# The first loads and the norm of the row tiles put in another order

**Trace summary.** One profiled execution on the slowest core, in us unless ns is written; L12 is line 12 of the kernel. 1 busy time (PEld: TensorE's weight loads), 2 busy tenths in 40 slices (PEclk: granted clock), 3 DMA queues, 4 the chain that ended last, 5 costly groups with the idle time before them and its releaser, 6 DMA issues.

```text
span 1408.0 us, 26595 instructions; the slowest of 8 cores (1392.4 to 1408.0 us)
## 1 busy us (share of the span) xinstructions
PE 1223.0 (87%) x9590; PEld 677.2 (48%) x9590; DVE 669.1 (48%) x1671; ACT 516.4 (37%) x1059; POOL 166.6 (12%) x170
## 2 busy tenths in 40 slices
PE   1888618999878989979989669989999999999997
PEld 1333313454445776844445444445555445555443
DVE  3335444544625666536749766532332223332355
ACT  4445444333335666534458653321111001111222
POOL 1000011100025665410000000001000000000000
PEclk9999858999987778559999889999999999999999
DMA  9864405200035344628267968546936001962022
GB/s 236 161 136 96 102 21 102 31 1 11 27 69 118 82 107 113 107 64 201 76 177 220 196 191 252 165 98 102 145 62 97 1 1 30 149 116 44 16 119 107
DMA packets 120415, 145.99 MB, mean 104 GB/s; under 512 B 14606, under 2 KB 94750, under 8 KB 120255
## 3 DMA queue, kind: packets, MB, share of 16 engines
q1 hardware_dynamic: 69263, 109.67, 28.1%
q0 software_dynamic: 51024, 34.62, 18.2%
HBM read 160.87 MB, written 19.17 MB: 128 GB/s over the span
## 4 chain that ended last, share of the span: by engine, by line
PE 75%; DMA 9%; DVE 7%; issue 4%; ACT 4%; SPq 0%; DVEq 0%; POOL 0%; ACTq 0%; POOLq 0%
PE ps L403 40%; PE ps L2502 12%; PE ps L404 6%; DMA wsl_m<-w_in 3%; PE ps L1107 3%; DMA qb_qb<-q_d 2%; PE ps L834 2%; PE ps L1722 1%; PE ps L466 1%; PE ps L1431 1%; DMA wk_wk<-w_mk 1%; PE ps L2353 1%; PE ps L1441 1%; DVE Kt_at L2285 1%; DMA u_d<-upad_bu 1%
## 5 line engine op out<-in xcount | busy, mean ns | idle before, releaser
L403 PE MATMUL ps<-hT_m,wsl_m 128*128 128x512 bf16 (+1 forms) x840 | 178.9, 353 | 10.1 <-DMA wsl_m<-w_in 6.5
L2484 ACT ACTIVATE sgf_f<-ps 128x416 f32<-128x416 f32 (+1 forms) x110 | 56.7, 515 | 330.1 <-PE ps L404 330.1
L2493 DVE TENSOR_TENSOR aT_f<-ps,sgf_f 128x416 bf16<-128x416 f32 (+1 forms) x110 | 64.7, 588 | 217.5 <-PE ps L404 217.5
L2502 PE MATMUL ps<-wdn_f,aT_f 128*128 128x512 bf16 (+1 forms) x748 | 162.1, 379 | 3.4 <-DVE aT_f L2493 2.1
L403 PE MATMUL ps<-hT_m,wg_f 128*128 128x416 bf16 (+1 forms) x770 | 153.5, 340 | 0.7 <-ACTq L412 0.7
L403 PE MATMUL ps<-hT_m,wu_f 128*128 128x416 bf16 (+1 forms) x770 | 153.4, 339 | 0.0
L2502 PEld LDWEIGHTS ps<-wdn_f,aT_f 128*128 128x128 bf16 (+1 forms) x748 | 71.6, 97 | 93.6 <-issue 8.8
L403 PEld LDWEIGHTS ps<-hT_m,wsl_m 128*128 128x128 bf16 x840 | 72.4, 101 | 87.1 <-issue 25.2
L403 PEld LDWEIGHTS ps<-hT_m,wg_f 128*128 128x128 bf16 x770 | 75.4, 98 | 60.5 <-issue 2.2
L403 PEld LDWEIGHTS ps<-hT_m,wu_f 128*128 128x128 bf16 x770 | 75.7, 98 | 59.9 <-issue 1.4
L2511 DVE TENSOR_TENSOR x_x<-ps,x_x 128x512 f32<-128x512 f32 (+1 forms) x68 | 46.7, 688 | 73.1 <-PE ps L2502 73.1
(11 more groups left out here) (362 smaller groups left out, 2184.3 us busy)
## 6 DMA issues: line engine op xcount, KB each, us to landing
Kt_at<-cmk SPq DMA_DIRECT2D x32, 512.0 KB, 5.6
Vt_as<-cmv SPq DMA_DIRECT2D x32, 512.0 KB, 6.5
Z_bu<-u_d SPq DMA_DIRECT2D x64, 135.0 KB, 3.4
xin_b<-x_p SPq DMA_DIRECT2D x16, 512.0 KB, 9.4
xr_xr<-x_p SPq DMA_DIRECT2D x16, 512.0 KB, 5.9
y_p<-x_x SPq DMA_DIRECT2D x16, 512.0 KB, 2.7
wdn_f<-w_down POOLq DMA_DIRECT2D x4, 1408.0 KB, 20.0
wg_f<-w_gate POOLq DMA_DIRECT2D x10, 512.0 KB, 8.7
```

The lines of the kernel that those rows point to most:

```text
L403: pe.e.matmul(out, lhsT=lhs(kc), rhs=rhs(kc), start=(kc == 0), stop=False)
L2484: act.e.activation(out=sgf[q % 3][:, 0:n], in_=ps[2 * (q % 3)][:, 0:n], func=AF.Silu).then_inc(*up("act_f", "sg", q))
L2493: dve.e.tensor_tensor(out=aT[:, f, t0:t0 + n], in0=ps[2 * (q % 3) + 1][:, 0:n], in1=sgf[q % 3][:, 0:n], op=ALU.mult).then_inc(*up("dve_f", ...
L2502: ins = pe.e.matmul(ps[6 + half][:n, :], lhsT=aT[:, k, t * 128:t * 128 + n], rhs=wdn[half][:, k, :], start=(k == 0), stop=(k == 10))
```

**Timings so far.**

| what | value |
|---|---|
| time, median of 3 | 1418.12 us |
| the profiled execution, its time and its span | 1409.88 us, 1408.0 us |
| TensorE busy (matmul) | 1223.0 us, 87% |
| VectorE, ScalarE busy | 669.1 us, 516.4 us |
| chain that ended last | PE 75%, DMA 9%, DVE 7% |

**Computes.**

```python
def rms_norm(x, g, eps=1e-6):
    xf = x.astype(jnp.float32)
    y = xf * lax.rsqrt(jnp.mean(xf * xf, axis=-1, keepdims=True) + eps)
    return (y * g.astype(jnp.float32)).astype(x.dtype)

def parallel_mixer(h, conv_buf, ...):       # h = rms_norm(x, norm_mix)
    p = h @ w_in                            # (.., 1024) @ (1024, 3080)
    u = p[..., O_GLU_A:O_GLU_B] * jax.nn.sigmoid(p[..., O_GLU_B:O_QKV])   # 512 columns each
    c, new_conv_buf = causal_depthwise_conv(u, conv_buf, conv_w)          # width 31
    c = jax.nn.silu(layer_norm(c + conv_b, conv_ln_g, conv_ln_b))
    ...
```

**Change tried.** The weight columns of the GLU are loaded in groups of 128, 128 and 256 instead of 128 and 384. SyncE issues the loads of row tiles 4 to 7 only when the second group has landed. The steps at which a tile is loaded, squared, scaled and transposed come from tables: the Sqrt of block 0 stands right behind the square of tile 3, and tiles 4 to 7 are squared at steps 5 and 6, scaled at step 7 and transposed at steps 7 and 8. The constants of the convolution (`dve_cw`) and the transposes of the cache rows (`pe_cc`) move to later steps, and SyncE issues a unit's copies ahead of the row tiles of its step. The name of a semaphore that isn't used any more is dropped.

```diff
@@ -514,6 +514,7 @@
             sp.e.dma_start(out=xin[t % 8][:rows(t), :], in_=x_tile(t)).then_inc(*up16("xin%d" % (t % 8), t))
         sp.e.dma_start(out=pc[:], in_=pc_d[:, :]).then_inc(*up16("pc"))
         sp.e.dma_start(out=gam[:], in_=pr_d[:, PR_GMIX:PR_GMIX + 1024]).then_inc(*up16("gam", 0))
+        sp.wait_ge(*on("glu1", 1))
         for t in range(4, 8):
             sp.e.dma_start(out=xin[t % 8][:rows(t), :], in_=x_tile(t)).then_inc(*up16("xin%d" % (t % 8), t))
         sp.e.dma_start(out=prb[:, 0:8], in_=pr_d[:, PR_ALOG:PR_ALOG + 8]).then_inc(*up16("prb"))
@@ -542,7 +543,7 @@
             *up16(sem, *step))
 
     def pool_start(pool):
-        for i, (c0, nc_) in enumerate(((0, 128), (128, 384))):
+        for i, (c0, nc_) in enumerate(((0, 128), (128, 128), (256, 256))):
             load3(pool, wsl[1][:, :, c0:c0 + nc_], w_in, 512 + c0, nc_, "glu%d" % i, 0)
             load3(pool, wsl[0][:, :, c0:c0 + nc_], w_in, c0, nc_, "glu%d" % i, 1)
         load3(pool, wg8[:, :, :], w_in, 3072, 8, "wgt")
@@ -773,13 +774,23 @@
             *up16("eb%d" % (t % 2), t))
 
 
+    SQ_AT = {-4: (0,), -3: (1,), -2: (2,), -1: (3,), 5: (4, 5), 6: (6, 7), 7: (8, 9), 8: (10, 11),
+             9: (12,), 10: (13, 14), 11: (15,), 12: (16,)}
+    ROOT_AT = {-1: 0, 6: 1, 8: 2, 11: 3, 12: 4}
+    SC_AT = {0: (0,), 1: (1,), 2: (2,), 3: (3,), 7: (4, 5, 6, 7), 9: (8,), 10: (9,), 11: (10,), 12: (11, 12),
+             13: (13,), 14: (14,), 15: (15,), 16: (16,)}
+    TR_AT = {1: (0,), 2: (1,), 3: (2,), 4: (3,), 7: (4,), 8: (5, 6, 7), 9: (8,), 10: (9,), 11: (10,), 12: (11,),
+             13: (12,), 14: (13,), 15: (14,), 16: (15,), 17: (16,)}
+    X_AT = {4: (8, 9), 5: (10, 11), 7: (12,), 8: (13, 14), 9: (15,), 10: (16,)}
+    CC_AT = {11: 0, 12: 1, 13: 2, 15: 3}
+
     def pe_glu(pe, g):
         b, c, n = g // 4, g % 4, ng(g)
         t0 = b * 512
         if c == 0:
             normed(pe, min(b * 4 + 3, NT))
         if b == 0:
-            pe.wait_ge(*on("glu%d" % min(c, 1), 1))
+            pe.wait_ge(*on("glu%d" % min(c, 2), 1))
         if g >= 2:
             pe.wait_ge(*on("dve_u", "u", g - 2))
         ba = 2 + (g % 2) * 2
@@ -865,8 +876,7 @@
 
     def pe_cc(pe, c):
         pe.wait_ge(*on("cc"))
-        if c >= 1:
-            pe.wait_ge(*on("act_u", "cc", c - 1))
+        pe.wait_ge(*(on("act_ln", "m", c // 3) if c % 3 == 0 else on("act_u", "cc", c - 1)))
         for g4 in range(4):
             ins = pe.e.transpose(out=ps[1][:, g4 * 120:(g4 + 1) * 120], in_=cc_in[:, g4, c * 128:(c + 1) * 128],
                                  identity=ident_f[0:120, 0:120])
@@ -899,10 +909,10 @@
     def pe_mean(pe, b):
         n = ng(b * 4)
         cT_ready(pe, b, 3)
+        if b in (1, 2):
+            pe.wait_ge(*on("act_u", "cc", b + 1))
         if b >= 1:
             pe.wait_ge(*on("act_ln", "m", b - 1))
-        else:
-            pe.wait_ge(*on("act_u", "cc", 3))
         for c in range(4):
             ins = pe.e.matmul(ps[1][:, 0:n], lhsT=onesc[:], rhs=cT[:, c, b * 512:b * 512 + n], start=(c == 0),
                               stop=(c == 3))
@@ -965,12 +975,12 @@
     def pe_mix1(pe):
         pe.wait_ge(*on("dve_c", "idb"))
         for k in range(K0, K1):
-            if 0 <= k <= NT:
-                norm_transpose(pe, k, rows(k))
+            for t in TR_AT.get(k, ()):
+                norm_transpose(pe, t, rows(t))
             if 0 <= k - 4 < 20:
                 pe_glu(pe, k - 4)
-            if 0 <= k - 5 < 4:
-                pe_cc(pe, k - 5)
+            if k in CC_AT:
+                pe_cc(pe, CC_AT[k])
             if 0 <= k - 6 < 16:
                 pe_conv(pe, k - 6)
             b, c = ln_unit(k, 7)
@@ -988,16 +998,17 @@
 
     def act_mix1(act):
         for k in range(K0, K1):
-            if 0 <= k <= NT and k % 2 == 0:
-                norm_evict_act(act, k, rows(k), k * 128, hT)
+            for t in TR_AT.get(k, ()):
+                if t % 2 == 0:
+                    norm_evict_act(act, t, rows(t), t * 128, hT)
             if 0 <= k - 4 < 20:
                 if k == 4:
                     act.wait_ge(*on("pc"))
                 act_glu(act, k - 4)
             if 0 <= k - 6 < 16:
                 act_conv(act, k - 6)
-            if 0 <= k - 5 < 4:
-                act_cc(act, k - 5)
+            if k in CC_AT:
+                act_cc(act, CC_AT[k])
             if 16 <= k - 4 < 20:
                 act_us(act, k - 4)
             b, c = ln_unit(k, 7)
@@ -1006,10 +1017,10 @@
             b, c = ln_unit(k, 12)
             if b is not None:
                 act_ln2(act, b, c)
-            if 0 <= k + 6 <= NT:
-                act_sq1(act, k + 6)
-            if k % 4 == 2 and 0 <= (k + 2) // 4 <= 4:
-                act_root1(act, (k + 2) // 4)
+            for t in SQ_AT.get(k, ()):
+                act_sq1(act, t)
+            if k in ROOT_AT:
+                act_root1(act, ROOT_AT[k])
             b, c = ln_unit(k, 8)
             if b is not None and c == 3:
                 act_ln1(act, b)
@@ -1023,17 +1034,18 @@
     def dve_mix1(dve):
         dve_consts(dve)
         for k in range(K0, K1):
-            if 0 <= k + 1 <= NT:
-                dve_scale1(dve, k + 1)
-            if 0 <= k <= NT and k % 2 == 1:
-                norm_evict_dve(dve, k, rows(k), k * 128, hT)
-            if 1 <= k < 5:
-                dve_cw(dve, k - 1)
+            for t in SC_AT.get(k, ()):
+                dve_scale1(dve, t)
+            for t in TR_AT.get(k, ()):
+                if t % 2 == 1:
+                    norm_evict_dve(dve, t, rows(t), t * 128, hT)
             b, c = ln_unit(k, 7)
             if b is not None:
                 dve_csq(dve, b, c)
             if 0 <= k - 4 < 20:
                 dve_glu(dve, k - 4)
+            if 4 <= k < 8:
+                dve_cw(dve, k - 4)
             if 16 <= k - 4 < 20:
                 if k == 20:
                     dve.wait_ge(*on("pc"))
@@ -1043,25 +1055,24 @@
             b, c = ln_unit(k, 12)
             if b is not None:
                 dve_ln1(dve, b, c)
-            if k % 4 == 2 and 0 <= (k + 2) // 4 <= 4:
-                dve_mean1(dve, (k + 2) // 4)
-                dve_recip1(dve, (k + 2) // 4)
+            if k in ROOT_AT:
+                dve_mean1(dve, ROOT_AT[k])
+                dve_recip1(dve, ROOT_AT[k])
 
     def sp_mix1(sp):
         sp.wait_ge(*on("dve_u", "pad"))
         sp.e.dma_start(out=u_d[:, :, 0:32].rearrange("c p t -> p c t"), in_=upad[:, :, 0:32]).then_inc(
             *up16("ud", "pad"))
         for k in range(1, 24):
-            if k == 4:
-                sp_cc(sp)
+            if 0 <= k - 4 < 16:
+                sp_shift(sp, k - 4)
             if k == 20:
                 sp_tails(sp)
-            t = k + 7
-            if 8 <= t <= NT:
+            for t in X_AT.get(k, ()):
                 sp.wait_ge(*on("dve_n", "xn", t - 8))
                 sp.e.dma_start(out=xin[t % 8][:rows(t), :], in_=x_tile(t)).then_inc(*up16("xin%d" % (t % 8), t))
-            if 0 <= k - 4 < 16:
-                sp_shift(sp, k - 4)
+            if k == 6:
+                sp_cc(sp)
         sp.wait_ge(*on("act_ln", "otl"))
         sp.e.dma_start(out=nconv_p[:, :], in_=otl[0:30, :]).then_inc(*up16("out"))
         sp.wait_ge(*on("act_ln", "otl2"))
```

**After the run.** Slower: a run takes 1.2% more time than it did.

The changed kernel took 1433.94 us (median of 4 runs, 1433.22 to 1436.4) against 1418.07 for the kernel before; the ratio is 1.0116, with a 95% interval from 1.0095 to 1.0136. The profile after is of core 4, its slowest: the execution took 1434.1 us, its span is 1432.5.

A forecast was written before the change was run, and what follows sets the result against it. The first mixer stage was taken as TensorE-bound once steady, its first 57 us bound by loads and a serial norm chain. 11 us gained less 5 saves 6 to 7: 1418.1 less 6.6 is 1411.5 us, range 1404 to 1418.

The forecast's parts named there:

- The first GLU product at about 27: First mixer stage, front: with root 0 straight behind tile 3's square and other work moved behind, start at about 27, not 34.0.
- the forecast's 4.6: ScalarE's queue, block 0: the Sqrt starts 4.6 us after its input was written, held by a square of tile 4.
- The smaller weight groups let units 2 and 3 start 11 us earlier: First stage, GLU weight loads: 128 columns replace the awaited 384-column group, so units 2 and 3 start about 11 us earlier.
- 21.7 and half as much again: Second weight group of 128 columns: landing near 27, reckoned from the first group's 21.7 us with half as much again.
- not 42: Weight loads of the first stage: the 256-column group was to land near 42.
- The burst of three transposes costs about 5 us: Ahead of unit 4: tiles 4 to 7 handled in one burst, three transposes at 1.95 us each, about 5 us given back.
- sum of 11 less 5: First stage in total: 11 us earlier start less 5 us for the burst, 6 to 7 us saved.
- The stages behind the barrier did keep their length: Rest of the kernel: all stages behind barriers were to keep their length.
- The strongest way to end slower: First stage: 256-column group and tiles 4 to 7 share queues with convolution copies; burst and repeated wait add 12 us, about 1424.
- the one of 4.9 us that the forecast took as unchanged: The convolution's later wait for its shifted copy, 4.9 us, said to move with the query weights' load and stay unchanged.

**Why the prediction was wrong.**

The prediction was 1411.5 us, in a range from 1404 to 1418; the kernel took 1433.94. The main cause of the slowdown is that the norm of row tiles 8 to 16 lost its lead. Put alone into the kernel before, the new steps of these tiles made it take 1434.54 us instead of 1414.97, ratio 1.0161 [1.012, 1.0202], the whole loss.

**The first GLU product at about 27: right.** It started at 27.12 instead of 33.98. Some 3.2 us of that come with the earlier norm (the transpose of tile 3 ran at 25.05 instead of 28.25), in which the Sqrt of block 0 now follows its input at once; before, it began 4.4 us behind the end of its input (the forecast's 4.6 counts from that instruction's start). The other 3.7 us are the transpose of tile 4, which no longer stands ahead of the product.

**The smaller weight groups let units 2 and 3 start 11 us earlier: right for unit 2, wrong for unit 3.** The second group was there by 24.2 us, when the loads held back for it were issued, and not near 27 (21.7 and half as much again, the forecast's reckoning, would be 32.6). The 256-column group landed at about 38.8, not 42. Units 1 and 2 started 13.9 and 15.0 us earlier, and unit 3 only 4.6: the transpose of tile 4 stands ahead of it and waited 6.82 us for scaled rows. ScalarE did the squares of tiles 6 and 7 only behind the eviction of convolution 0, at 48.6, though it had stood idle from 37.8 to 42.5; in a kernel with both squares moved there they waited for no load. Holding back the loads of tiles 4 to 7 isn't the cause: without the hold and with the old weight groups the same transpose waited 6.83 us. The three weight groups alone in the kernel before gave 1411.3 us, ratio 0.9973 [0.996, 0.9986].

**The burst of three transposes costs about 5 us: right in size.** From the transpose of tile 5 at 62.97 to unit 4 at 69.00 it took 6.0 us. By then the front's gain was spent: unit 4 started 2.0 us later than before, where the sum of 11 less 5 (taken as 6.6) had it earlier.

**The sum of 11 less 5, with nothing for the rest of the stage: the step that failed.** The stages behind the barrier did keep their length (1201.5 and 1202.8 us). Within the first stage the sum had one cost, for tiles 4 to 7, and none for tiles 8 to 16, although the tables in the diff move those as well; 21.1 of the stage's 23.1 us were lost behind the start of unit 4. Before, tile 8 was squared at step 2, the Sqrt of block 2 stood at step 6, the scale of tile 8 at step 7 and its transpose at step 8. The change has them at 7, 8, 9 and 9. A transpose then finds its whole chain still ahead of it, and every link of the chain stands behind other work in an in-order queue: squares behind the eviction of a convolution that TensorE has just done, the Sqrt behind its table load of 1.28 us, the scale behind the Sqrt. The Trainium skill's page "PSUM — Partial Sum Buffer", section "Engine vs sequencer instructions", says that the queues of ScalarE and VectorE are strict FIFO; the trace agrees: the loads of tiles 10 and 11 were issued at 51.0 and landed 6.4 us later (median), yet ScalarE stood idle for 3.13 us ahead of the eviction of convolution 2 at 76.45 and squared them only behind it. TensorE waited for scaled rows 6.5, 4.2 and 5.6 us at steps 9, 11 and 12, and 4.0 us at step 16 for the eviction of tile 15. From 22 us on its waits for scaled rows were 23.6 us instead of 2.7, with 6.8 of them for tile 4; those for weights and copies fell by 8.5.

**The price of a wait was also missed.** The same 1032 matmuls of the stage took 131.8 us instead of 121.5, at a mean granted clock of 0.81 instead of 0.86, because after such gaps products ran at 0.45 us a matmul instead of 0.24. The stage's loss of 23.1 us is 12.7 of idle time and 10.4 of slower matmuls. With the new steps of tiles 8 to 16 alone the stage lost 24.5 us, 17.1 of idle time and 7.4 of slower matmuls.

**The strongest way to end slower, loads that crowd the convolution's copies (1424): the wrong mechanism.** The waits for copies fell from 12.1 to 7.8 us; the one of 4.9 us that the forecast took as unchanged was gone, and one of 1.95 stood ahead of the first convolution. With the loads of the kernel before put back into the changed one, it still took 1437.9 us, ratio 1.0162 [1.0135, 1.019].

**The counter-check.** With the lead given back to tiles 8 to 16 in the changed kernel it took 1422.34 us, ratio 1.0039 [1.0023, 1.0055]: two thirds of the loss are gone, although in it TensorE waited 9.2 us for an eviction in the burst of tiles 5 to 7, where it had waited 0.9. That kernel was 11.2 us late at unit 4 and 10.4 at the end of the stage, so behind unit 4 nothing more was lost. With the norm of all tiles from 4 on ahead by a step, the waits for scaled rows are gone, and a single execution took 1417.53 us against 1414.83 before; unit 4 again started late, by 1.9 us, now behind waits for evictions (10.0 us in the stage). How much each of the front's parts adds or takes by itself, other than the weight groups, was not measured: the hold on tiles 4 to 7, the constants of the convolution and the cache rows at later steps, and SyncE's new order.

**What to carry to other kernels.**

When a diff moves the steps of a software pipeline, count for each producer how many steps it stands ahead of its consumer, for all tiles and not only for those that the change is about: a lead of zero puts the whole chain, table loads and other work of the in-order queues included, into the consumer's path once per block. A saving at the front is worth only what the next link lets through; follow the start of every unit, not the first. And price a wait of TensorE of some us at more than its length, where the matmuls behind it run at the lower clock: the two stages split above lost 1.8 and 1.4 times their additional idle time.

**What the runs showed of the hardware.**

The half pace after short gaps was dearer than I had thought: in this stage the slower matmuls (10.4 us) cost nearly as much as the additional idle time (12.7). In the changed kernel unit 8, behind waits of 5.6 and 1.1 us, ran 3.14 us for its first 7 matmuls, while unit 9, 9 us later, took 1.67. The share isn't fixed: with the new steps of tiles 8 to 16 alone it was 7.4 us beside 17.1.

A switch of ScalarE's table costs 1.28 us, and here a Sqrt between tanh work pays it each way. The Trainium skill's page "ScalarE: Activation LUTs", section "What ACT_TABLE_LOAD costs", puts a switch at about 1283 ns and a drain of about 1380 ns more; the trace has the 1283 ns, and no drain of that size: the load began at 79.77 and the Sqrt at 81.06. Nor does it show one right behind other work: in the kernel before a square's last instruction ended at 62.01, the load began at 62.03 and the Sqrt at 63.32.

One queue entry with a late load holds two engines: the square of a tile of 16 rows, one step too early, made TensorE wait 9.06 us, by way of ScalarE's and VectorE's queues. Moved one step later, with nothing else changed, it left a wait of 2.22 us there, and the kernel's ratio to the kernel before fell from 1.01 [1.0065, 1.0134] to 1.0039 [1.0023, 1.0055].
